# A hybrid attention layer: TensorE takes attention slots in pairs, VectorE follows an order sorted by due times

### What is the reference?

```python
def reference(x, ...):                       # x (8, 4096, 1024) float32, one layer
    h = rms_norm(x, norm_gain)
    z = h @ w_in                             # 1024 -> 6144
    x_lru, g_lru, zq, zk, zv, g_att = split(z)
    xc = causal_depthwise_conv(x_lru, conv_w, conv_b)
    y_lru = rg_lru(xc, ...) * silu(g_lru)    # linear recurrence over the 4096 rows
    q, k = rms_norm(zq, q_gain), rms_norm(zk, k_gain)      # 8 heads, 2 components of 64
    # causal; per head: (softmax(q1 k1 / 8 + bias) - lam softmax(q2 k2 / 8 + bias)) v
    att = diff_attention(q, k, zv, rel_bias, lam)
    att = rms_norm(att, subln_gain) * (1 - lam_init)
    y_att = att * silu(g_att)
    return x + concat(y_lru, y_att) @ w_out  # 2048 -> 1024
```

### What was edited?

A tile's parts A and B are cut into 4, 4 and 8 matmuls in place of 6, 5 and 5. TensorE takes slots two at a time: the scores of both, then the weighted sums of both, then the pieces and transposes of both. ScalarE's square of A and tanh of B come one slot later in its list. VectorE's list is made by a sort: each operation has a time from which it is taken to be ready, a time at which it is due and a length, all in slots, and of those ready the one due first is put next. Two operations of VectorE are each split in two (v and gate; combine and row squares). GpSimd's list follows VectorE's. No arithmetic changes. The transposes Y of finished rows come a slot or more later.

```diff
-A_CUT = [(0, 6), (6, 11), (11, 16)]
+A_CUT = [(0, 4), (4, 8), (8, 16)]
...
 def slot_tables():
-    fill, act, dve, pool = {}, {}, {}, {}
+    fill, act = {}, {}
     def put(t, s_, item):
         t.setdefault(s_, []).append(item)
+    y_slot, at = {}, 0
+    for m in range(128):
+        at = max(at, CHUNK_END[m] + 7)
+        while at < 8 * NST and at % 8 != 3:
+            at += 1
+        y_slot[m] = at
+        at += 1
+    nslot = at + 3
+    nslot += nslot % 2
+    todo = []
+    def task(kind, n, ready, due, length):
+        todo.append((ready, due, length, kind, n))
     for h in range(8):
         for i in range(16):
@@ -170,39 +187,47 @@
                 put(fill, b + k, ("A", n, lo, hi))
                 put(fill, b + 4 + k, ("B", n, lo, hi))
             put(fill, b + 15, ("T", n, 0, 0))
-            put(act, b + 2, ("zs", n))
-            put(act, b + 6, ("th", n))
-            put(dve, b + 3, ("zg", n))
-            put(dve, b + 7, ("vg", n))
-            put(dve, b + 4, ("red", n))
-            put(dve, b + 7, ("norm", n))
-            put(dve, b + 15, ("tev", n))
-            put(pool, b + 5, ("st", n))
-    y_slot, at = {}, 0
+            put(act, b + 3, ("zs", n))
+            put(act, b + 7, ("th", n))
+            task("zg", n, b + 4.1, b + 7.6, 0.5)
+            task("red", n, b + 4.6, b + 8, 0.5)
+            task("norm", n, b + 8.0, b + 14, 0.5)
+            task("V", n, b + 8.1, b + 11, 0.3)
+            task("gate", n, b + 8.1, b + 11, 0.3)
+            task("tev", n, b + 15.9, b + 16.9, 0.3)
     for m in range(128):
         e = CHUNK_END[m]
-        put(dve, e, ("acc", m))
-        put(dve, e + 1, ("o", m))
-        put(pool, e + 2, ("ts", m))
-        put(dve, e + 4, ("y", m))
-        at = max(at, e + 6)
-        while at < 8 * NST and at % 8 != 3:
-            at += 1
-        y_slot[m] = at
-        put(fill, at, ("Y", m, 0, 0))
-        put(dve, at, ("yev", m))
-        at += 1
-    last = at + 2
-    rank = {k: i for i, k in enumerate(("zg", "vg", "o", "y", "norm", "red", "tev", "yev", "fac", "acc"))}
+        base = e - e % 2
+        task("acc", m, base + 0.9, base + 2.4, 0.5)
+        task("o", m, base + 1.5, base + 4, 0.7)
+        task("ssq", m, base + 2.3, base + 4, 0.5)
+        task("y", m, base + 4.2, base + 5.5, 0.5)
+        put(fill, y_slot[m], ("Y", m, 0, 0))
+        b = y_slot[m] - y_slot[m] % 2
+        task("yev", m, b + 1.8, b + 2.9, 0.2)
     for g in range(NG):
         if biased(g):
-            put(dve, NST + g, ("fac", g))
-    for v in dve.values():
-        v.sort(key=lambda it: rank[it[0]])
-    return fill, act, dve, pool, y_slot, last
-FILL, ACT_AT, DVE_AT, POOL_AT, Y_SLOT, NSLOT = slot_tables()
+            s_ = NST + g
+            w = PV_SLOT[g]
+            task("fac", g, s_ + (0.95 if s_ % 2 == 0 else 0.65), w - w % 2 + 0.3, 0.4)
+    todo.sort()
+    order, held, now, k = [], [], 0.0, 0
+    while k < len(todo) or held:
+        while k < len(todo) and todo[k][0] <= now:
+            held.append(todo[k])
+            k += 1
+        if not held:
+            now = todo[k][0]
+            continue
+        held.sort(key=lambda it: it[1])
+        _, _, length, kind, n = held.pop(0)
+        now += length
+        order.append((kind, n))
+    pool = [("st" if kind == "red" else "ts", n) for kind, n in order if kind in ("red", "ssq")]
+    return fill, act, order, pool, y_slot, nslot
+FILL, ACT_AT, DVE_ORDER, POOL_ORDER, Y_SLOT, NSLOT = slot_tables()
...
     def tensor_heads(pe):
         pe.wait_ge(s_idb, 1)
-        for s_ in range(NSLOT):
-            g = s_ - NST
-            if 0 <= g < NG:
-                scores(pe, g)
-            for gg_ in PV_AT.get(s_, []):
-                weighted_sum(pe, gg_)
-            for kind, n, lo, hi in FILL.get(s_, []):
-                if kind == "T":
-                    turn_qk(pe, n)
-                elif kind == "Y":
-                    turn_y(pe, n)
-                else:
-                    projection_piece(pe, kind, n, lo, hi)
+        for s0 in range(0, NSLOT, 2):
+            for s_ in (s0, s0 + 1):
+                if 0 <= s_ - NST < NG:
+                    scores(pe, s_ - NST)
+            for s_ in (s0, s0 + 1):
+                for g in PV_AT.get(s_, []):
+                    weighted_sum(pe, g)
+            for s_ in (s0, s0 + 1):
+                for kind, n, lo, hi in FILL.get(s_, []):
+                    if kind == "T":
+                        turn_qk(pe, n)
+                    elif kind == "Y":
+                        turn_y(pe, n)
+                    else:
+                        projection_piece(pe, kind, n, lo, hi)
...
-        def keep_vg(n):
+        def keep_v(n):
             h, i = divmod(n, 16)
             p = ORDER[i]
-            b = ps[:, 7, :].rearrange("p (t x) -> p t x", t=2)
             v.wait_ge(s_th, n + 1)
             if h >= 2:
                 v.wait_ge(s_pv, (h - 1) * NST - (17 if i < 2 else 0))
-            v.tensor_copy(out=Vb[h % 2][:, 2 * p:2 * p + 2, 0:128], in_=b[:, :, 0:128]).then_inc(s_vc, 1)
+            v.tensor_copy(out=Vb[h % 2][:, 2 * p:2 * p + 2, 0:128], in_=ps[:, 7, :].rearrange("p (t x) -> p t x", t=2)[:, :, 0:128]).then_inc(s_vc, 1)
+        def keep_gate(n):
+            h, i = divmod(n, 16)
+            p = ORDER[i]
+            v.wait_ge(s_th, n + 1)
             if h >= 2:
                 v.wait_ge(s_y, 2 * ((h - 2) * 16 + CHUNKS.index(p)) + 2)
-            v.scalar_tensor_tensor(out=sg[h % 2][:, 2 * p:2 * p + 2, :], in0=tg_[n % 2][:], scalar=1.0, in1=b[:, :, 128:256],
-                                   op0=ALU.add, op1=ALU.mult).then_inc(s_sg, 1)
+            v.scalar_tensor_tensor(out=sg[h % 2][:, 2 * p:2 * p + 2, :], in0=tg_[n % 2][:], scalar=1.0,
+                                   in1=ps[:, 7, :].rearrange("p (t x) -> p t x", t=2)[:, :, 128:256], op0=ALU.add, op1=ALU.mult).then_inc(s_sg, 1)
...
                 v.scalar_tensor_tensor(out=o_[:, j, :], in0=a_[:, j, 129:257], scalar=t_[:, 2 + j:3 + j], in1=a_[:, j, 0:128],
                                        op0=ALU.mult, op1=ALU.add).then_inc(s_o, 1)
+        def row_squares(m):
+            t_, o_ = tl[m % NYN], ot[m % NOT]
             for j in range(2):
                 v.wait_ge(s_o, 2 * m + j + 1)
                 v.wait_ge(s_ssq, 2 * m + j)
...
-        for s_ in range(NSLOT):
-            for kind, n in DVE_AT.get(s_, []):
...
+        for kind, n in DVE_ORDER:
+            if kind == "fac":
+                factor(n)
...
+        for kind, n in POOL_ORDER:
+            if kind == "st":
+                power_qk(n)
+                h = n // 16 + 2
+                if n % 16 == 15 and h < 8:
+                    g.wait_ge(s_pA, 16 * (h - 1))
+                    g.wait_ge(s_pB, 16 * (h - 1))
+                    load_wh(g, h)
+            else:
+                power_rows(n)
+                if n == 112:
+                    g.wait_ge(s_pA, 128)
+                    g.wait_ge(s_pB, 128)
+                    g.dma_start(out=wo[:, 0:8, :], in_=wout_d[0:1024, :].rearrange("(k p) n -> p k n", p=128)).then_inc(d_wo, 16)
+                if n >= 113 and n % 2 == 1:
+                    scale_row((n - 113) // 2)
```

More of the change, by code:

```diff
@@ L859, in keep_y @@
             v.tensor_copy(out=yat[m % NYA][:], in_=psb[7][:, 0:256]).then_inc(s_yev, 1)
-        for s_ in range(NSLOT):
-            for kind, n in DVE_AT.get(s_, []):
[L863 to L882, removed]
+        for kind, n in DVE_ORDER:
+            if kind == "fac":
+                factor(n)
+            elif kind == "zg":
+                keep_z(n)
+            elif kind == "red":
+                sum_squares(n)
+            elif kind == "norm":
+                normalise_qk(n)
+            elif kind == "tev":
+                keep_qk(n)
+            elif kind == "V":
+                keep_v(n)
+            elif kind == "gate":
+                keep_gate(n)
+            elif kind == "acc":
+                keep_sums(n)
+            elif kind == "o":
+                combine(n)
+            elif kind == "ssq":
+                row_squares(n)
+            elif kind == "y":
+                gate_rows(n)
+            else:
+                keep_y(n)
     def gpsimd_engine(g):
@@ L941, in gpsimd_heads @@
         g.wait_ge(s_oc, 1)
[L942 to L976, removed]
@@ L977, in gpsimd_heads, with power_qk, power_rows @@
-        assert wrow == 8
+        def power_qk(n):
+            z = zst[n % 2]
+            g.wait_ge(s_red, n + 1)
+            g.tensor_scalar(out=z[:, 0:8], in0=z[:, 0:8], scalar1=1.0 / 64, scalar2=EPS, op0=ALU.mult, op1=ALU.add).then_inc(s_zm, 1)
+            g.wait_ge(s_zm, n + 1)
+            if n >= 2:
+                g.wait_ge(s_norm, n - 1)
+            g.tensor_tensor(out=z[:, 8:16], in0=z[:, 0:8], in1=mh8[:], op=ALU.pow).then_inc(s_zr, 1)
+        def power_rows(m):
+            t_, l1 = tl[m % NYN], accs[m % NAC][:, :, 128]
+            g.wait_ge(s_acc, m + 1)
```

(16 more changed lines are left out.)

### What does the profiler show before the change?

One profiled execution on the slowest core, in us unless ns is written; L12 is line 12 of the kernel. 1 busy time (PEld: TensorE's weight loads), 2 busy tenths in 40 slices (PEclk: granted clock), 3 DMA queues, 4 the chain that ended last, 5 costly groups with the idle time before them and its releaser, 6 DMA issues.

```text
span 2531.8 us, 63179 instructions; the slowest of 8 cores (2515.8 to 2531.8 us)
## 1 busy us (share of the span) xinstructions
PE 2143.6 (85%) x20370; PEld 1312.5 (52%) x20370; DVE 1245.8 (49%) x3115; ACT 1489.6 (59%) x1813; POOL 583.9 (23%) x991
## 2 busy tenths in 40 slices
PE   5788888666888988898898898889889889886998
PEld 3443333244555655565565565556556555553443
DVE  4677777733454454545445445454445444441111
ACT  3767777611566766766676676676667668780000
POOL 5531111122222222222222222222222222220000
PEclk9889999777999999999999999999999999898999
DMA  7341112020100200100020020010000003115665
GB/s 166 117 82 30 30 30 38 26 19 1 19 7 7 24 6 7 18 13 7 6 24 7 7 24 6 7 17 13 7 7 6 7 7 58 34 35 168 220 230 181
DMA packets 112416, 108.89 MB, mean 43 GB/s; under 512 B 55107, under 2 KB 97516, under 8 KB 112108
## 3 DMA queue, kind: packets, MB, share of 16 engines
q1 hardware_dynamic: 56252, 72.87, 9.4%
q0 software_dynamic: 51248, 15.21, 6.4%
q10 hardware_dynamic: 4608, 16.78, 1.6%
HBM read 86.47 MB, written 33.57 MB: 47 GB/s over the span
## 4 chain that ended last, share of the span: by engine, by line
PE 55%; DVE 15%; issue 12%; ACT 10%; DMA 4%; POOL 2%; DVEq 1%; ACTq 0%; SPq 0%; POOLq 0%
PE ps L468 15%; PE ps L521 14%; PE ps L500 9%; PE ps L555 7%; PE ps L405 7%; ACT pt L649 6%; DMA mixc<-mixscr 3%; DVE accs L824 2%; DVE zn L795 2%; PE ps L450 2%; DVE qk L804 2%; DVE ot L836 1%; DVE junk L841 1%; PE ps L399 1%; POOL zst L965 1%
## 5 line engine op out<-in xcount | busy, mean ns | idle before, releaser
L649 ACT ACTIVATE pt<-ps 128x1024 bf16<-128x1024 f32 (+1 forms) x1088 | 1057.3, 1001 | 470.9 <-PE ps L500 465.7
L468 PE MATMUL ps<-wh,xT 128*128 128x256 bf16 x4096 | 600.7, 286 | 218.4 <-DVE qk L804 141.9
L521 PE MATMUL ps<-Vb,pt 128*128 128x129 bf16 x8448 | 637.2, 223 | 7.7 <-issue 1.7
L521 PEld LDWEIGHTS ps<-Vb,pt 128*128 128x128 bf16 x8448 | 493.3, 98 | 184.9 <-issue 184.5
L468 PEld LDWEIGHTS ps<-wh,xT 128*128 128x128 bf16 x4096 | 379.1, 102 | 328.3 <-issue 277.3
L500 PE MATMUL ps<-qk 64*128 64x256 bf16 (+1 forms) x4352 | 424.3, 273 | 23.0 <-ACT pt L649 19.3
L405 PE MATMUL ps<-xT,wl 128*128 128x512 bf16 x1024 | 252.6, 400 | 4.1 <-DVE gg L726 2.7
L500 PEld LDWEIGHTS ps<-qk 64*128 64x128 bf16 x4352 | 127.7, 94 | 219.8 <-issue 186.1
L555 PE MATMUL ps<-wo,mixc 128*128 128x512 bf16 x1024 | 223.2, 381 | 18.3 <-DMA mixc<-mixscr 18.3
L781 DVE TENSOR_TENSOR zg<-ps,gain 128x512 f32<-128x512 f32 x128 | 88.2, 689 | 291.6 <-ACT zsq L655 291.6
L965 POOL TENSOR_TENSOR zst<-zst,mh 128x8 f32<-128x8 f32 x128 | 210.8, 1647 | 27.2 <-POOL zst L961 26.9
(11 more groups left out here) (87 smaller groups left out, 1979.8 us busy)
## 6 DMA issues: line engine op xcount, KB each, us to landing
xa<-x SPq DMA_DIRECT2D x32, 512.0 KB, 4.4
mixc<-mixscr SPq DMA_DIRECT2D x8, 2048.0 KB, 12.4
xres<-x SPq DMA_DIRECT2D x32, 512.0 KB, 5.7
out<-ores ACTq DMA_DIRECT2D x32, 512.0 KB, 5.7
mixscr<-ylb SPq DMA_DIRECT2D x64, 128.0 KB, 2.0
wh<-w_in POOLq DMA_DIRECT2D x32, 256.0 KB, 8.4
mixscr<-yat SPq DMA_DIRECT2D x128, 64.0 KB, 1.6
wl<-w_in POOLq DMA_DIRECT2D x16, 256.0 KB, 7.5
```

Source lines behind the costliest of these rows:

```text
L468: m = pe.matmul(ps[:, bank, t * 256:(t + 1) * 256], xT[:, k, (2 * p + t) * 128:(2 * p + t + 1) * 128], wh[h % 2][:, k, w0:w0 + 256], start ...
L521: m = pe.matmul(ps[:, 4 + j, c * 129:c * 129 + 129], p_[:, c, o:o + 128], Vb[h % 2][:, 2 * ks + kbl, 0:129], start=(first and kbl == 0 and ...
L649: act.activation(out=pt[g % NPT][:, :, 0:w], in_=ps[:, b:b + 2, 0:w], func=AF.Exp).then_inc(s_exp, 1)
```

### What were the times without the change?

| what | value |
|---|---|
| time, median of 3 runs | 2532.18 us (2531.61 to 2534.95) |
| profiled execution, its own time | 2533.48 us |
| its span, slowest core (all cores) | 2531.8 us (2515.8 to 2531.8) |
| TensorE matmuls busy | 2143.6 us, 85% |
| ScalarE busy | 1489.6 us, 59% |
| VectorE busy | 1245.8 us, 49% |
| GpSimd busy | 583.9 us, 23% |
| exponentials (L649) | x1088, 1057.3 us busy, idle before them 470.9 us |
| projection matmuls (L468) | x4096, 600.7 us busy, idle before them 218.4 us, of which 141.9 us until DVE qk L804 |
| chain of waits that ended last | PE 55%, DVE 15%, issue 12%, ACT 10% |

### What was expected?

The prediction took TensorE to bound the attention slots and ScalarE the last head. Its terms gave 2532 - 117 - 95 - 38 + 45 = 2327 us; it predicted 2325 us, 8 in 10 between 2262 and 2430 us.

### Did it help?

Faster: a run takes 9.7% less time than it did.

| what | before | changed |
|---|---|---|
| median of all runs | 2533.56 us (4 runs) | 2309.84 us (4 runs, 2277.34 to 2479.01) |
| changed / before | 1 | 0.9031, 95% interval 0.8982 to 0.908 |
| span of the profiled execution | 2531.8 us | 2292.9 us |

The chip sometimes runs the cores of one die at a lower clock for an execution, which the highest times of the changed kernel show; all ratios leave such executions out, and all traces are read on a core of a die that was spared. By the ratio the changed kernel takes 0.9031 x 2533.56 = 2288 us.

The account below looks back on a forecast made before the run.

Parts of the forecast that it names:

- The three gains: TensorE: waits for banks 6 and 7, 117 us; changes between 64-row and 128-row work, 95 us; first head's copy wait, 38 us.
- the last head would keep its time: Last head, without projections: bound by ScalarE, so its time was to stay unchanged.
- Changes between 64-row and 128-row matmuls cost time: Attention slots: pairs halve the two changes per slot, saving 0.10 us per slot, 95 us.
- The waits for banks 6 and 7 go: Attention slots: three quarters of TensorE's 0.16 us per slot waiting for VectorE to empty these banks goes, 117 us.
- Something is given back: Attention slots: paired score banks couple TensorE and ScalarE, and cleared sums and bias factors must come within a pair; 45 us lost.
- The first head: First head's projections: sorting puts the q and k copy first, saving 2.5 us in each of 15 tiles, 38 us.
- The strongest way to a slower kernel: VectorE's fixed list holds TensorE 0.6 us in each of 544 pairs, 2725 us; at 0.3 us, 2562 us; slower 0.08.

### Why was the prediction right?

The forecast was 2325 us, between 2262 and 2430 us, faster with 0.90; by the ratio of the runs it is 2288 us. The three gains and the loss to coupling are in the trace, with sizes off in both directions (bank waits and first head brought more, the coupling took more), and the sum was 37 us too high; that the last head would keep its time did not hold.

**The main cause.** The kernel is faster because TensorE, which sets the pace of the 952 slots with attention and projections, needs less time for the same matmuls and stands less: the stretch from the first score to the last projection matmul went from 1474.6 to 1282.8 us, 192 of the 239 us between the two traces. Pairs alone, with VectorE's old list, made the kernel 116 us faster (ratio 0.9541); VectorE's new list alone, with TensorE slot by slot and the old cuts, 96 us (0.962); both 245 us (0.9031).

**Changes between 64-row and 128-row matmuls cost time** (the scores use 64 rows of TensorE, the weighted sums and projections 128; forecast 0.10 us per slot, 95 us). With the pair kept and only the scores and sums of its two slots put in turn, which brings 728 such changes back, the kernel took 66 us more, most of it busy time of TensorE (61 us by the busy time per slot) and some of it a longer wait for bias factors (VectorE's product of a step's exponentials with the bias, which its weighted sum needs). A change costs 0.09 us, read twice from starts in the timeline (sixteen sums take 1.02 us ahead of scores, 0.93 us ahead of projections), and there are 924 fewer of them in the 952 slots: 83 us. The forecast had taken half of the 0.21 us for which the weight loads stand, and that half was a guess; that it came out near is luck. The Trainium skill, TensorEngine Tiling (Array Packing), section Tiling Modes, says that changing the tiling mode drains the TensorE. By that rule fewer changes save time; the trace agrees with the direction and shows 0.09 us for each. TensorE's busy time per slot, in 1000 to 1800 us, fell from 709.77 / 516 = 1.376 us to 748.90 / 596 = 1.257 us, 0.119 us, or 113 us in 952 slots. The two windows (busy time of TensorE, its weight loads, VectorE, ScalarE and GpSimd, then the granted clock, DMA share, GB/s), before and after:

```profile
1000.00:1800.00 800.00, 709.77 (x8390) 476.15 (x8389) 398.33 (x1199) 545.90 (x638) 208.34 (x378) 0.99 0.08 12
```

```profile
1000.00:1800.00 800.00, 748.90 (x9690) 588.10 (x9689) 464.82 (x1412) 616.51 (x738) 246.63 (x436) 0.99 0.07 12
```

The 30 us beyond the changes are not told apart: the ends of matmuls are modelled, and no run has pairs with the old cuts of the projections.

**The waits for banks 6 and 7 go** (the two PSUM banks of projections and transposes, which VectorE has to empty; forecast three quarters, 117 us). TensorE's waits from the first score to the last projection matmul (total us, times, longest us), before and then after:

```profile
PE ps L468 <- DVE qk L804: 96.3, 94, 4.0
PE ps L468 <- DVE yat L859: 55.4, 50, 2.0
PE ps L500 <- ACT pt L649: 6.4, 20, 0.7
```

```profile
PE ps L525 <- ACT pt L676: 40.2, 93, 0.6
PE ps L546 <- DVE pt L801: 15.1, 32, 1.2
PE ps L493 <- DVE qk L831: 9.3, 7, 1.4
PE ps L546 <- DVE accs L855: 2.7, 9, 0.6
```

The first two rows of before are the banks: 151.7 us, and 9.3 us after, 142 us less. Both parts of the change were needed: per slot, in 1000 to 1800 us, the bank waits were 0.153 us before and are 0.009 us after; with the list alone they were 0.031 us, but waits for bias factors of 0.105 us came; with pairs alone 0.106 us of bank waits stayed.

**Something is given back** (forecast 45 us, and that the two pairs of score banks couple TensorE and ScalarE). By the same rows the waits for exponentials, bias factors and cleared sums (VectorE's copy that empties the banks of the sums) went from 6.4 to 58.0 us, 52 us more. Two thirds of it is for exponentials. With pairs and VectorE's old list the wait for exponentials is as long (26.6 us in 1000 to 1800 us, against 28.0 us in the changed kernel), and with the scores and sums of a pair in turn it is 2.7 us: it comes with two scores in a row, as forecast.

**The first head** (forecast 38 us, from a wait of 3.56 us per tile for the copy of q and k, of which 2.5 us would go). It gained 55 us. The rows of TensorE in this stretch, before and then after (length, busy time, granted clock, DMA share, GB/s):

```profile
491.30:647.20 155.90, 94.57 (x578) 0.74 0.09 11
```

```profile
491.10:592.00 100.90, 73.23 (x576) 0.83 0.13 17
```

TensorE stood 61.3 us before and stands 27.7 us, 34 us less: the wait for the copy fell to 0.68 us per tile, and the wait of 11.5 us for the first tile stayed. The other 21 us are busy time of the same matmuls, and that is TensorE's clock, which the forecast left out. The mean granted clock, between the two levels of 1.2 and 2.4 GHz, rose from 0.74 to 0.83 of full speed as TensorE's busy share rose from 61 to 73%, and 32 projection matmuls, which took 5.1 to 6.5 us in all tiles but one, take 4.4 us at first and 3.65 us from 550 us on. The Trainium skill, TensorE: Matmul & The Clock Gate, Part 1, says that the default state is throttled and activity releases it. The two stretches agree.

**The last head would keep its time**, being bound by ScalarE, was the step that missed: it lost 10.7 us. Both other kernels with the list by due times (TensorE slot by slot; scores and sums of a pair in turn) lost as much there (168.9 and 168.4 us), and pairs with the old list did not (154.0 us against 156.7 us before). So this loss is the list's. The forecast took ScalarE as the limit of this head and left its waits out. Its waits for scores there, before and then after:

```profile
ACT pt L649 <- PE ps L500: 21.9, 40, 2.3
```

```profile
ACT pt L676 <- PE ps L525: 34.2, 33, 3.5
```

They are 12 us more, which is the loss; they are 35.2 and 34.4 us in the other two kernels with the list by due times, and 20.0 us in the one without. A likely reason, not shown, is that the due times count slots of one length, while without projections a slot is shorter, 156.7 / 145 = 1.08 us before. The timeline of the changed kernel shows one place where the list holds TensorE:

```profile
1911.46 0.61 DVE L886 SCALAR_TENSOR_TENSOR yn<-ot,tl,sg 128x128 bf16<-128x128 f32 x2 [0.94 <-POOL tl L999]
1911.99 0.69 DVE L855 COPY accs<-ps 128x516 f32<-128x516 f32 x1
1912.79 1.33 PEld L546 LDWEIGHTS ps<-Vb,pt 128*128 128x128 bf16 x13 [1.65 <-issue]
1912.82 1.46 PE L546 MATMUL ps<-Vb,pt 128*128 128x129 bf16 x12 [1.40 <-DVE accs L855]
```

VectorE stands 0.94 us for GpSimd's power of the last rows, and behind it in the list is the clearing of the sums, for which TensorE stands 1.40 us. TensorE's waits for cleared sums and bias factors are 5.2 us in all there, so such places are a part of the loss; the granted clock is also lower, 0.93 in all three kernels with the list against 0.96 before and 0.98 with pairs alone, and what each is worth stays open.

The sum with measured sizes goes by the profiled cores. From the first score to the last projection matmul TensorE's busy time fell by 93 us (1302.7 to 1209.6 us), its waits for banks by 142 us, its other waits rose by 52 us, and short gaps fell by 8 us; with 55 us in the first head, 11 us lost in the last and 3 us in the rest this is the 239 us between the traces, up to rounding. The 93 us are less than the 113 us of the window because the profiled core of the changed kernel ran at a lower clock from 600 to 750 us; on core 0, at 1.00, the busy time is 1183.2 us, 120 us less than before, where the clock was 0.98. The strongest way to a slower kernel, a wait of 0.3 to 0.6 us in every pair, didn't come: all waits that the engines put on TensorE are 48 us in 298 pairs, 0.16 us per pair.

### What carries over to other kernels?

Where scores with 64 rows and matmuls with 128 rows alternate, count the changes and group the like ones; the price of one is read from starts in the timeline, by the same work ahead of either kind. An engine with a fixed list should have its operations in the order in which others need them, and such a list holds for the work it was made for: a list made for TensorE's work in pairs moved the wait to another tile when TensorE went slot by slot, and cost 11 us in the head without projections. A list with other slot lengths for that head was not tried. Two parts that each look complete can be worth more together: test each alone before crediting either.

### What did the hardware show beside this?

Pulling waits out of a thinly used stretch raised TensorE's granted clock from a mean of 0.74 to 0.83, and this made the gain larger than the wait (55 us, of which 34 us are less standing and 21 us faster matmuls). The three kernels that have the shorter wait, the changed one on core 0 included, have 0.86 there and take 98.9 or 99.0 us; pairs with VectorE's old list, where the wait stays, have 0.72 and take 157.0 us.

In the other direction, the profiled core of the changed kernel (core 5) and core 4 beside it ran from 600 to 750 us at a granted clock of 0.81, while the other six cores ran the same stretch at 1.00. Core 5 was busy for 46.42 of the first 47 us, and eight projection matmuls took 1.15 us there (606.59 to 607.74 us) against 0.97 us at full clock. The stretch from the first score to the last projection matmul took 1282.8 us on this core and 1261.2 us on core 0. The kernel before, on the core that was profiled, shows 0.97 to 1.00 from 647 to 800 us. Three times of the changed kernel, 2277.34, 2293.01 and 2294.68 us, also lie further apart than the four of the kernel before, 2531.61 to 2536.72 us. What lowers the clock there wasn't tried.
